# Earlier weights for the second expert pair, first tokens in natural column order, and read-back tiles on VectorE, in a two-layer mixture-of-experts trunk

**Profiler page.** The page is one execution under the profiler, slowest core; times in us unless marked ns, Lnnn a source line. Parts: engine busy times, 40 slices in busy tenths (PEclk is TensorE's granted clock), DMA queues, the critical chain, the costliest instruction groups (busy, mean ns, idle before and its releaser), DMA issues.

```text
span 1321.6 us, 14888 instructions
## 1 busy us (share of the span) xinstructions
PE 1169.0 (88%) x5692; PEld 676.8 (51%) x5692; DVE 509.0 (39%) x1015; ACT 377.0 (29%) x811; POOL 263.0 (20%) x302
## 2 busy tenths in 40 slices
PE   6999888899989978887999998889998999778896
PEld 5888555555333323324778874565552333223374
DVE  6335545533521111118552454473353111111373
ACT  5235545501111111105332454463011111110342
POOL 4003420110111111105320233201002111110261
PEclk8999998999999999889999998999999999899998
DMA  8610004140999999986142100044049999999922
GB/s 256 217 68 1 0 1 176 56 168 23 406 373 420 419 422 420 420 353 256 64 132 84 68 1 1 0 176 191 32 169 390 398 419 419 422 420 419 369 87 80
DMA packets 74752, 290.64 MB, mean 220 GB/s; under 512 B 21065, under 2 KB 22089, under 8 KB 50880
## 3 DMA queue, kind: packets, MB, share of 16 engines
q1 hardware_dynamic: 64896, 269.88, 51.3%
q0 software_dynamic: 8640, 15.71, 3.1%
q10 hardware_dynamic: 1152, 4.19, 0.8%
HBM read 275.11 MB, written 30.41 MB: 231 GB/s over the span
## 4 chain that ended last, share of the span: by engine, by line
PE 65%; DMA 14%; DVE 9%; ACT 6%; SPq 4%; issue 2%; POOL 1%; DVEq 0%; ACTq 0%; POOLq 0%
PE bank L2010 12%; DMA low<-in_w_up 9%; PE bank L1920 8%; PE bank L1748 7%; PE bank L2027 5%; PE bank L1724 5%; PE bank L2111 4%; PE bank L1761 3%; PE bank L1712 3%; DMA high<-in_w_up 3%; PE bank L1772 3%; PE bank L1842 2%; PE bank L1990 2%; PE bank L1834 2%; ACT high L999 2%
## 5 line engine op out<-in xcount | busy, mean ns | idle before, releaser
L1489 DVE TENSOR_TENSOR high<-high,bank 128x256 f32<-128x256 f32 x32 | 19.4, 605 | 262.1 <-ACT high L1046 262.1
L1920 PE MATMUL bank<-low,high 128*128 128x512 f32 x256 | 113.2, 595 | 0.0
L2010 PE MATMUL bank<-low,high 128*64 128x512 f32 x384 | 94.3, 647 | 21.0 <-DMA low<-in_w_up 19.2
L2027 PE MATMUL bank<-low,high 128*64 128x512 f32 x352 | 83.8, 618 | 13.5 <-ACT high L1048 13.5
L688 POOL TENSOR_TENSOR low<-low 128x128 f32<-128x128 f32 (+3 forms) x64 | 65.6, 1045 | 137.0 <-DVE low L1307 137.0
L2010 PE MATMUL bank<-low 128*64 128x512 f32 x320 | 74.1, 617 | 12.3 <-DMA low<-in_w_up 12.3
L1046 ACT ACTIVATE high<-bank 128x256 f32<-128x256 f32 x32 | 12.3, 384 | 227.1 <-PE bank L2010 227.1
L1920 PEld LDWEIGHTS bank<-low,high 128*128 128x128 f32 x256 | 47.4, 190 | 53.9 <-issue 53.9
L715 POOL DMA_INDIRECT low<-x_rows,tok_i x30 | 31.1, 1037 | 217.5 <-PE bank L1981 181.6
L2010 PEld LDWEIGHTS bank<-low,high 128*64 128x64 f32 x384 | 31.6, 149 | 81.6 <-issue 78.3
L1496 DVE COPY high<-bank 128x512 f32<-128x512 f32 x32 | 22.1, 692 | 123.0 <-PE bank L2027 123.0
(11 more groups left out here) (288 smaller groups left out, 2341.5 us busy)
## 6 DMA issues: line engine op xcount, KB each, us to landing
low<-in_w_down SPq DMA_DIRECT2D x20, 2048.0 KB, 28.3
low<-in_w_gate SPq DMA_DIRECT2D x18, 2048.0 KB, 26.4
low<-in_w_up SPq DMA_DIRECT2D x18, 2048.0 KB, 31.4
high<-in_w_gate SPq DMA_DIRECT2D x10, 2048.0 KB, 22.6
high<-in_w_up SPq DMA_DIRECT2D x10, 2048.0 KB, 27.9
high<-in_w_down SPq DMA_DIRECT2D x10, 2048.0 KB, 28.2
low<-in_w_in SPq DMA_DIRECT2D x6, 2048.0 KB, 12.8
low<-in_w_out SPq DMA_DIRECT2D x2, 4096.0 KB, 13.4
```

Of the source, the lines that this page charges most:

```text
L1920: last = pe.matmul(ps(2 * (k % 2) + kind), oT[kind][:, m, t * P:(t + 1) * P], w_o[:, c, half * HALF:(half + 1) * HALF], start=(m == 0), st ...
L2010: last = pe.matmul(ps(2 + b, lo=SLOT * e, hi=SLOT * (e + 1)), xgT[b][:, c, SLOT * e:SLOT * (e + 1)], w_gu[2 * slot + e][:, :, c], start=(c ...
L2027: last = pe.matmul(ps(6 + half, lo=SLOT * e, hi=SLOT * (e + 1)), hidT[b][:, j, SLOT * e:SLOT * (e + 1)], w_dn[2 * slot + e][:, j, half * H ...
```

**Timings so far.**

| | before |
|---|---|
| median of 3 runs | 1324.8 us (1324.53 to 1325.17) |
| profiled execution | 1323.49 us, span 1321.6 us |
| TensorE busy | 1169.0 us (88%) |
| VectorE, ScalarE, GpSimd busy | 509.0, 377.0, 263.0 us |
| DMA | 290.64 MB, mean 220 GB/s |
| granted TensorE clock, mean | 0.964 of full speed |
| chain that ended last | TensorE 65%, DMA 14%, VectorE 9%, ScalarE 6%, SyncE's queue 4% |

**Reference program.**

```python
for i in range(DEPTH):                       # DEPTH = 2
    ...
    h = h + mixed @ w_out[i]
    h = h + hier_moe(rmsnorm(h, g_moe[i]), w_rg[i], b_rg[i], w_re[i], b_re[i],
                     w_gate[i], w_up[i], w_down[i])
    gate = jax.nn.sigmoid(rmsnorm(h, g_ple[i]) @ w_pg[i])
    h = h + gate * (p[i] @ w_pe[i])

# hier_moe, D = 1024, D_EXPERT = 256, 32 experts
for e in range(N_EXPERTS):
    hid = jax.nn.silu(t @ w_gate[e]) * (t @ w_up[e])
    y = y + combine[:, e:e + 1] * (hid @ w_down[e])
```

**Change tried.**

1. Weights: expert 0 of pair 1, and the gate matrix of its expert 1, are asked for right behind pair 0; the rest of pair 1 where all of it was. The credit of the counting semaphores is adapted (`halves`).
2. First tokens: TensorE reads h in its natural column order instead of every eighth column, and the eviction to `tok_first` writes the reordered columns. The last two embedding products go to banks 4 and 7 instead of 2 and 3, so that the gather waits for six evictions of embeddings instead of eight. The transpositions wait for both evictions.
3. The waits of ScalarE and VectorE for `last_ready` move from ahead of the first pair to the eviction of its output, and GpSimd begins that work at `first_rows` instead of `g_flip`.
4. Read-back tiles 1 and 3 are weighted and added on VectorE, by the same function as tiles 0 and 2, instead of on GpSimd.

```diff
-    halves = [int(b == 2) for b in range(RING)]
+    halves = [int(b > 0) for b in range(RING)]
...
-    h_back = Signal("h_back", 4)
...
+    EMB_BANK = (0, 1, 2, 3, 0, 1, 4, 7)
+    by_q = tok_first.rearrange("p (c q) -> p q c", c=DC)
+
+    def first_half(g):
+        return by_q[:, g * P // 2:(g + 1) * P // 2], ps(2 + g).rearrange("p (q c) -> p q c", c=DC)
...
+                def load_one(n, b, x, gate=True, rest=True):
+                    one = w_pair[b][:, x]
+                    if gate:
+                        sp.dma_start(one[:, 0:DC * DE], gate_v[L * PAIRS + n][:, x]).then_inc(gu_in[b].sem, 16)
+                    if rest:
+                        sp.dma_start(one[:, DC * DE:2 * DC * DE], up_v[L * PAIRS + n][:, x]).then_inc(gu_in[b].sem, 16)
+                        sp.dma_start(one[:, 2 * DC * DE:EXPERT], down_v[L * PAIRS + n][:, x]).then_inc(dn_in[b].sem, 16)
+
                 sp.wait_ge(ml_o.sem, ml_o.at(L, UNITS))
                 load_gate_up(0, 0)
                 load_down(0, 0)
+                load_one(1, 1, 0)
+                assert SLOT_AT[3] + DC * DE <= X_LO
+                load_one(1, 1, 1, rest=False)
...
                 sp.wait_ge(wo_done.sem, wo_done.at(L, 2 * NT))
-                load_gate_up(1, 1)
-                load_down(1, 1)
...
+                load_one(1, 1, 1, gate=False)
 
                 load_one(2, 2, 1)
...
-                pool.wait_ge(g_flip.sem, g_flip.at(L, 2))
+                pool.wait_ge(first_rows.sem, first_rows.at(L, 2))
...
-                def from_memory(k, t):
-
-                    buffer, value = BACK[t]
-                    pool.wait_ge(back_in[buffer].sem, back_in[buffer].at(L, value))
-                    alone(pool)
-                    for a in range(2):
-                        pool.tensor_scalar(back[t][:, a], back[t][:, a], back_w[:, a, t:t + 1], None, ALU.mult).then_inc(step.add(L), 1)
-                    step.wait(L)
-                    for a in range(2):
-                        pool.tensor_tensor(h[:, t], h[:, t], back[t][:, a], ALU.add).then_inc(h_back.sem, 1)
-                        pool.wait_ge(h_back.sem, h_back.at(L, 2 * k + a + 1))
-
...
-                from_memory(0, 1)
                 ple_root(0)
                 ple_root(1)
-                from_memory(1, 3)
...
-                    act.activation(emb_new[:, t % 2, (k % 2) * HALF:(k % 2 + 1) * HALF], ps(k % 4), ACT.Copy).then_inc(emb_out.sem, 1)
+                    act.activation(emb_new[:, t % 2, (k % 2) * HALF:(k % 2 + 1) * HALF], ps(EMB_BANK[k]), ACT.Copy).then_inc(emb_out.sem, 1)
...
-                act.activation(tok_first[:, 0:HALF], ps(2), ACT.Copy).then_inc(first_out[0].sem, 1)
+                act.activation(*first_half(0), ACT.Copy).then_inc(first_out[0].sem, 1)
...
+                    act.wait_ge(last_ready.sem, last_ready.at(L, 1))
                     act.activation(y_out[b][:, HALF:D], ps(7), ACT.Copy).then_inc(y_act.sem, 1)
 
-                act.wait_ge(last_ready.sem, last_ready.at(L, 1))
-                alone(act)
...
+                    dve.wait_ge(last_ready.sem, last_ready.at(L, 1))
                     dve.tensor_copy(y_out[b][:, 0:HALF], ps(6)).then_inc(y_dve.sem, 1)
...
-                dve.tensor_copy(tok_first[:, HALF:D], ps(3)).then_inc(first_out[1].sem, 1)
+                dve.tensor_copy(*first_half(1)).then_inc(first_out[1].sem, 1)
...
-                dve.wait_ge(last_ready.sem, last_ready.at(L, 1))
-                alone(dve)
...
-                gate_low(1, 0)
-                gate_low(1, 1)
-                dve.wait_ge(h_back.sem, h_back.at(L, 2))
+                from_memory(1)
                 from_banks(1)
-                for c in range(2, DC):
+                for c in range(DC):
                     gate_low(1, c)
...
-                    dve.wait_ge(h_back.sem, h_back.at(L, 4))
+                    from_memory(3)
                     from_banks(3)
...
-                    else:
+                    elif k < 6:
                         pe.wait_ge(emb_out.sem, emb_out.at(L, k - 3))
                     for j in range(PC):
-                        last = pe.matmul(ps(k % 4), pT[:, j, t * P:(t + 1) * P], w_e[:, j, cols], start=(j == 0), stop=(j == PC - 1))
+                        last = pe.matmul(ps(EMB_BANK[k]), pT[:, j, t * P:(t + 1) * P], w_e[:, j, cols], start=(j == 0), stop=(j == PC - 1))
...
-                            last = pe.matmul(ps(2 + g), pick[:, t], h[:, t].rearrange("p (q c) -> p c q", c=DC)[:, 4 * g:4 * g + 4],
+                            last = pe.matmul(ps(2 + g), pick[:, t], h[:, t, g * HALF:(g + 1) * HALF],
                                              start=(t == 0), stop=(t == NT - 1))
                         last.then_inc(first_rows.sem, 1)
                     for g in range(2):
                         pe.wait_ge(first_out[g].sem, first_out[g].at(L, 1))
+                    for g in range(2):
                         for c in range(4 * g, 4 * g + 4):
...
-                pe.wait_ge(emb_out.sem, emb_out.at(L, 2 * NT))
+                pe.wait_ge(emb_out.sem, emb_out.at(L, 2 * NT - 2))
                 first_tokens()
```

**Predicted.** The weight stream was taken to set the expert stage's pace, with two starts to move. 19 us for the stages plus 8 for the tails make 27, less 2 for full-ring gaps: 1300 us, range 1291 to 1309.

**Effect.** The edit saved 2.3% of the run time.

| | before | changed |
|---|---|---|
| median | 1324.66 us (4 runs, 1320.68 to 1325.17) | 1291.91 us (4 runs, 1291.14 to 1294.0) |
| ratio, 95% interval | | 0.9771 (0.9747 to 0.9796) |
| profiled execution's span | 1321.6 us | 1289.4 us |
| granted clock, mean | 0.964 | 0.973 |
| GpSimd busy | 263.0 us | 219.2 us |

The kernel is 32.8 us faster by the medians, about 30 by the ratio.

What follows compares the result with a forecast made beforehand.

Steps and rivals of the forecast that it cites:

- The stage: Expert stages: both starts move by 9 to 10 us, so each stage ends about 9.5 earlier, 19 us for two layers.
- a full ring: Weight stream: gaps while the ring is full take 2 us off the sum of 27.
- two starts matter: Expert stage: pair 3's load waits until the first pair gives its slot back, so bytes and first pair both count.
- The step about the bytes: Expert stage's weight stream: 4.2 MB of pair 1 move ahead from 330 us; at 420 GB/s, 10.0 us per layer.
- The step about the first pair: Start of expert stage: gather starts some 1.3 us earlier and takes 8 less; first expert matmuls from 361.4 to about 352.6.
- The tail: Read-back after the experts: tiles on VectorE cost 2.6 instead of about 11.6 us; 3 us last layer, 5 first.
- The gather's term: Gather of first tokens: 16 strided matmuls take 15.06 us, in natural order 7, so 8 us less.

**Why the prediction was right in sign and range, and which terms were off.**

The main cause of the gain has two halves. The expert stage starts from two gates, the weight stream and the first pair, and the change moves both: with both moved and nothing else the kernel took 0.9847 of the time before (0.9823 to 0.9871), 19 to 20 us less, with the early weights alone 1.0 (0.9983 to 1.0017), with the early first tokens alone 0.9936 (0.9915 to 0.9957). The second half is the tail, where two read-back tiles leave GpSimd: that alone gave 0.9916 (0.9892 to 0.994), 10 to 11 us. In what follows, the placing of last rows is the work with which TensorE begins the tail, and pair 14 is the last of the 16 pairs but one.

- **1300 us was forecast, 1291 to 1309 as the range; 1291.9 came, at its edge.** By spans, 32.2 us went instead of 25; by the ratio, it is about 30.
- **The stage: 19 us less 2 for a full ring were forecast, 17.5 came (9.6 and 7.9).** The size is right, in part by luck (next point). The reading that two starts matter was right as well: the weights ahead alone left DMA at 91 GB/s between 360 and 370 us, waiting for the ring.
- **The step about the bytes failed in its rate.** It counted 4.2 MB as 10.0 us of head start in each layer, and took off only 2 us in all for gaps while the ring is full. Little more than the first half counts: with 2.1 MB ahead pair 14's matmuls started 4.9 us earlier, with 4.2 MB only 0 to 1.4 more, and the whole kernel took 0.9767 of the time before (0.974 to 0.9795) with half of the early bytes against 0.9771 (0.9747 to 0.9796) with all of them. Once the ring of three pairs is full, a byte that came earlier makes DMA wait longer: 320 GB/s at 350 to 360 us with all, 426 with half. From 340 to 360 us the whole change moves 1.6 MB less than the kernel with half, which at 420 GB/s is an estimate of 3.8 us lost in one layer, where the forecast took off 1. That the total still fitted is luck: closing the gaps that the stream had before gave some 3 us per layer (the early first tokens alone, 251.4 for 254.4 us from the projection's last block to pair 14), and the forecast had not set these apart.
- **The step about the first pair was right.** Forecast: expert matmuls from 361.4 to about 352.6. Counted from the projection, they moved by 8.4 us (46.1 to 37.7). The 16 matmuls in natural order took 6.96 for 15.06 us, forecast 7. The next pair moved by 13.2 (63.7 to 50.5), as the wait in front of the first SiLU went (3.1 us, 1.28 of them the load of an activation table) and the first pair's down matmuls took 3.65 for 5.35 us, the granted clock at 370 to 380 us having been 0.83 before. The stream of weights took part of that back, since pair 14 moved by 9.6 and 9.1. How much the later wait for `last_ready` gives by itself, no run shows.
- **The tail was under-sized: 8 us forecast, 12.3 came by the two traces, 10 to 11 by the times of the kernel with the two read-back tiles moved alone.** For tile 1, 3 us were forecast and 3.0 came in each layer (TensorE's last placing of rows, counted from the first). For tile 3 in layer 0, 2 more were forecast; putting it back on GpSimd cost 4.1 us in that layer. Single traces are no finer than this: with both tiles on GpSimd the tail of layer 0 took 362.3 to 365.6 us in four kernels. In layer 1 a further part is the clock, next point.
- **Not forecast: the clock.** In the kernel before, TensorE ran at 0.50 of the full clock (the level of 1.2 GHz) between 213 and 216 us and at 0.66 on the mean between 1264 and 1269; the changed kernel's trace has 1.00 at 213 to 216. The first accounts for the 2.4 us ahead of layer 0's experts, where nothing was changed: at 207 us the kernel before is 0.8 us ahead, at 221 us 2.4 behind. The second stretched the placing of last rows to 3.03 from 1.98 us and the transposition behind it, 1.7 us together; two kernels with the same tail and the full clock at that place took 74.3 and 74.5 us from the placing to the end, for 75.6, so that 1.1 to 1.3 us of it last. Together they are about half of the 7 us that the forecast missed, and they belong to the traces, not to the change. The last block of layer 0's projection starts at 312.5 to 312.9 us in three of the eight kernels' traces and at 314.2 to 315.2 in the other five, whose granted clock at 213 to 216 us was 0.50 to 0.75; four of the five have the early first tokens, as the changed kernel has. The runs of the kernel before spread over 1320.7 to 1325.2 us here, and their median was about 1320 on two other chips.

The rows for that, the stretches of the kernel before (first columns the stretch; last: granted clock, DMA share, GB/s) and the rows of the last placing in the timelines of the kernel before and of the changed one:

```profile
213.00:216.00 3.00, 3.00 (x13) 1.79 (x12) 1.30 (x3) 1.36 (x5) 0.00 (x0) 0.50 1.02 421
...
1264.00:1269.00 5.00, 4.66 (x14) 2.85 (x15) 4.26 (x7) 3.20 (x5) 1.60 (x2) 0.66 0.72 253
```

```profile
1264.34 3.03 PE L2095 MATMUL bank<-high 128*128 128x512 f32 x4 [1.49 <-DVE low L1613]
```

```profile
1234.55 1.98 PE L2087 MATMUL bank<-high 128*128 128x512 f32 x4 [1.34 <-DVE low L1606]
```

- **Why more work on VectorE cost nothing.** The change gives it two tiles of 2.6 us per layer, and its busy time fell from 509.0 to 508.7 us. The 32 g_lo operations together fell from 30.2 to 21.7 us, and that is nearly the 9.5 us by which the weighting of read-back tiles grew (from 11.0 to 20.5). Their single durations, in both kernels (min/median/max ns):

```profile
L1542 DVE SCALAR_TENSOR_TENSOR g_lo<-high,g_norm,g_hi x32: 737/742/2904, 603.2 to 1267.5; 128x512 fp32r<-128x512 f32 x32
```

```profile
L1535 DVE SCALAR_TENSOR_TENSOR g_lo<-high,g_norm,g_hi x32: 741/744/747, 591.2 to 1239.0; 128x512 fp32r<-128x512 f32 x32
```

The median is the same; before, single ones took up to 2.9 us, which is as long as one GpSimd operation on a tile:

```profile
L794 POOL TENSOR_SCALAR low<-low,high x8: 2858/2900/3982, 602.1 to 1272.6; 128x1024 f32<-128x1024 f32 x8
```

All the kernels agree: the longest g_lo operation took 2894 to 2909 ns in the four that have tiles 1 and 3 on GpSimd, and 746 or 747 ns in the four whose tile 1 is on VectorE, also in the one whose tile 3 stayed on GpSimd, where the two works don't overlap.

These readings agree with the Trainium skill, "SBUF — State Buffer", section "SBUF: two separate sides": VectorE, when it reads two SBUF inputs, and a GpSimd operation that reads SBUF lock the same port pair for a whole instruction, and the later one waits. The forecast had this from the rows as a mean (1.28 against 0.67 us) and gave it the right sign and size: 7 operations were to give back 4.2 us, and seven that took 8.99 us before take 4.7 at the new pace (5.38 us for 8).

The gather's term rests on the time of one matmul. Its 16 took 15.06 us reading every eighth float and 6.96 reading neighbours (1098 against 592 ns each in the trace). That fits the note on SBUF cachelines in the Trainium skill, "SBUF — State Buffer", section "Door 1: The DMA port swizzle": a read is slowed when each access falls in a new line of 16 bytes, and here a step was 32.

**What to carry to other kernels.**

When a ring of buffers stands between a saturated stream and its consumer, a load put earlier is worth its bytes only as long as the first slot comes free in time: find both gates (bytes before the stage, and the first release of a slot) and move them together. Count the gain up to the point where the ring is full, and take the rest of the early bytes as worth little: here the first 2.1 MB gave 4.9 us per layer and the next 2.1 MB 0 to 1.4. An operation moved from GpSimd to VectorE can be free for VectorE when the two had been blocking each other; look at the maximum of an operation's duration, not only at its median (742 and 744 ns here, with maxima of 2904 and 747).

**What the runs showed of the hardware.**

The granted clock of TensorE explains single microseconds that look like effects. The same 32 matmuls of pair 14 took 7.1 to 10.0 us in different traces, and which ones were slow changed from kernel to kernel: 7.09 in layer 0 with half of the early bytes, at a granted clock of 1.00, and 9.93 with all, at 0.50 and 0.56 for the first 6 us. Intervals that end at the start of such a block, as the one used here, agree within 1.2 us between the two layers in seven of the eight kernels, while ends of stages differ by up to 3.5 us (284.7 and 281.2 us with the two read-back tiles moved alone).
